# Sending eighty late weight blocks of a decoder kernel in groups of four

**Trace summary.** How to read it: one execution, slowest core, us unless ns; L and a number is a source line. 1 busy time by engine, 2 the same in 40 slices (tenths; PEclk the granted TensorE clock), 3 DMA queues, 4 the chain that set the end, 5 groups by cost and what they waited for, 6 DMA issues and landing times.

```text
span 526.2 us, 7308 instructions; the slowest of 8 cores (491.0 to 526.2 us)
## 1 busy us (share of the span) xinstructions
PE 498.3 (95%) x3058; PEld 298.8 (57%) x3058; DVE 148.8 (28%) x231; ACT 146.8 (28%) x244; POOL 29.9 (6%) x37
## 2 busy tenths in 40 slices
PE   0999997999999989999999989999999999999995
PEld 0756562653555546766666538888897333333443
DVE  2635625922423164222221551000000101001003
ACT  4334529313313242222220142233323100001003
POOL 4412100260000000000000000000000000000000
PEclk9999999999999998888888888889999888888787
DMA  7999999999999999999997999987879999999921
GB/s 221 333 345 309 334 334 341 318 343 335 305 336 342 316 331 333 344 312 338 342 315 252 280 327 347 334 275 225 252 229 291 315 341 345 308 339 345 323 91 40
DMA packets 44504, 159.01 MB, mean 302 GB/s; under 512 B 5252, under 2 KB 5510, under 8 KB 44472
## 3 DMA queue, kind: packets, MB, share of 16 engines
q1 hardware_dynamic: 44312, 158.34, 92.0%
q10 hardware_dynamic: 160, 0.21, 0.1%
HBM read 157.99 MB, written 0.54 MB: 301 GB/s over the span
## 4 chain that ended last, share of the span: by engine, by line
PE 90%; DVE 4%; ACT 3%; DMA 1%; issue 1%; SPq 0%; DVEq 0%; ACTq 0%
PE bank L839 39%; PE bank L829 12%; PE bank L830 11%; PE bank L831 11%; PE bank L976 6%; PE bank L920 3%; PE bank L1010 2%; DMA cols_sb<-in_cols 1%; DVE slot L1344 1%; PE bank L983 1%; ACT k_swap L1243 1%; PE bank L1040 1%; PE bank L840 1%; DVE slot L1338 1%; DVE k_rot L1456 1%
## 5 line engine op out<-in xcount | busy, mean ns | idle before, releaser
L839 PE MATMUL bank<-raw,h 128*64 128x512 f32 x256 | 126.0, 634 | 0.0
L840 PE MATMUL bank<-raw,h 128*64 128x512 f32 x256 | 126.0, 634 | 0.0
L839 PEld LDWEIGHTS bank<-raw,h 128*64 128x64 f32 x256 | 33.7, 143 | 63.5 <-issue 63.5
L829 PE MATMUL bank<-slot,slot 128*128 128x512 f32 x128 | 52.5, 410 | 15.8 <-DVE slot L1344 15.8
L1338 DVE SCALAR_TENSOR_TENSOR slot<-raw,cols_sb,slot 128x512 fp32r<-128x512 f32 x48 | 35.9, 790 | 64.7 <-ACT slot L1146 64.6
L830 PE MATMUL bank<-slot,slot 128*128 128x512 f32 x128 | 50.9, 398 | 0.0
L831 PE MATMUL bank<-slot,slot 128*128 128x512 f32 x128 | 50.7, 396 | 0.0
L1146 ACT ACTIVATE slot<-raw,cols_sb 128x512 fp32r<-128x512 f32 x48 | 32.0, 715 | 63.2 <-PE bank L831 56.8
L1344 DVE TENSOR_TENSOR slot<-raw,slot 128x1024 fp32r<-128x1024 f32 x24 | 30.8, 1283 | 63.6 <-ACT slot L1151 62.9
L829 PEld LDWEIGHTS bank<-slot,slot 128*128 128x128 f32 x128 | 24.6, 192 | 31.2 <-issue 24.0
L1279 ACT ACTIVATE ctx_sb<-bank,cols_sb 128x512 f32<-128x512 f32 x32 | 22.0, 688 | 60.9 <-PE bank L831 60.9
(11 more groups left out here) (171 smaller groups left out, 652.5 us busy)
## 6 DMA issues: line engine op xcount, KB each, us to landing
raw<-in_w_stream SPq DMA_DIRECT2D x291, 512.0 KB, 17.1
raw<-in_x_t SPq DMA_DIRECT2D x8, 512.0 KB, 13.9
raw<-in_w_stream SPq DMA_DIRECT2D x2, 256.0 KB, 18.0
out<-ple SPq DMA_DIRECT2D x1, 320.0 KB, 2.4
turn_sb<-in_c_turn SPq DMA_DIRECT2D x2, 128.0 KB, 15.3
table<-bias_row SPq DMA_DIRECT2D x8, 32.0 KB, 11.1
out<-ple ACTq DMA_DIRECT2D x1, 192.0 KB, 2.7
onehot<-in_c_onehot SPq DMA_DIRECT2D x1, 66.0 KB
```

The source lines that it names most:

```text
L829: pe.matmul(acc, st_hi, mv_hi, start=first, stop=False)
L839: pe.matmul(acc[0:OWN, :], st, left, start=first, stop=last)
L840: return pe.matmul(acc[OWN:P, :], st, right, start=first, stop=last)
```

**Timings so far.**

| what | value |
| --- | --- |
| median of 3 runs | 527.77 us |
| the profiled execution | 528.31 us |
| its span on the slowest core (5) | 526.2 us, granted TensorE clock 0.899 |
| spans of cores 0 to 7 | 513.0, 509.6, 494.2, 491.0, 524.6, 526.2, 493.8, 491.5 us |
| their granted clocks | 0.937, 0.940, 0.990, 0.991, 0.898, 0.899, 0.991, 0.992 |
| PE, DVE, ACT busy | 95%, 28%, 28% of the span |
| DMA | 159.01 MB at 302 GB/s |
| issue queue from 300 to 500 us, core 5: waits for PE L840, L976, L831 | 59.7, 59.7, 13.0 us |
| the same on core 2 | 58.1, 25.3, 13.1 us |
| PE of core 2 from 330 to 494 us: waits for block transfers | 4.5 us in 9 waits |

**Reference program.**

```python
def reference(x, p, g_mix, w_in, w_a, w_b, w_out, g_ple, w_ple_gate, w_ple_proj, rel_bias, g_final):
    B, S, _ = x.shape                      # 1, 512; D_MODEL 2048
    h = rms_norm(x, g_mix[0])
    proj = h @ w_in[0]
    q_a, k_a, v_a, z_a, q_b, k_b, v_b, z_b, g_a, g_b = jnp.split(proj, split_at, axis=-1)
    y_a = moba_attention(q_a, k_a, v_a, rel_bias) * jax.nn.silu(z_a)
    y_b = retention(q_b, k_b, v_b) * jax.nn.silu(z_b)
    merged = jax.nn.sigmoid(g_a) * (y_a @ w_a[0]) + jax.nn.sigmoid(g_b) * (y_b @ w_b[0])
    x = x + merged @ w_out[0]
    hp = rms_norm(x, g_ple[0])
    x = x + jax.nn.sigmoid(hp @ w_ple_gate[0]) * (p[0] @ w_ple_proj[0])
    return rms_norm(x, g_final)
```

**Patch.** Of the last 88 blocks the first 80 are sent as 20 groups of four. A group is one transfer of 2 MB. In DRAM the 16 KB of each partition lie in one piece (a second input array, arranged on the host), and in SBUF they fill four neighbouring slots whose first number is a multiple of four, below slot 32. A group is issued when all four slots are empty, and all its blocks wait for the one transfer. The last 8 blocks stay single.

```diff
+GROUPED, SINGLE_END, TOGETHER = 80, 8, 4
...
+QUEUED = [e[1] for e in QUEUE if e[0] in BLOCKS]
+FIRST_GROUPED = len(QUEUED) - SINGLE_END - GROUPED
+
+LEADS = {QUEUED[n]: QUEUED[n:n + TOGETHER] for n in range(FIRST_GROUPED, FIRST_GROUPED + GROUPED, TOGETHER)}
+LED_BY = {s: first for first, group in LEADS.items() for s in group[1:]}
...
             fits = [place for place in free if place[0] not in until or
-                    used_at[s] < until[place[0]]]
+                    used_at[LEADS[s][-1] if s in LEADS else s] < until[place[0]]]
+            if s in LEADS:
+                at = {slot: (slot, former) for slot, former in fits if slot < NAT_SLOT}
+                groups = [[at[slot + i] for i in range(TOGETHER)] for slot, _ in fits
+                          if slot % TOGETHER == 0 and all(slot + i in at for i in range(TOGETHER))]
+                if not groups:
+                    return
+                for block, place in zip(LEADS[s], groups[0]):
+                    queue.pop(0)
+                    free.remove(place)
+                    lands[block] = place
+                continue
...
+    groups = [over_groups(f"group{i}", [P, TOGETHER * STEP]) for i in range(NAT_SLOT // TOGETHER)]
...
         def landing(s):
-            return raw_landed[LANDS[s][0]], 16 * LANDINGS[s]
+            lead = LED_BY.get(s, s)
+            return raw_landed[LANDS[lead][0]], 16 * LANDINGS[lead]
...
                     s = e[1]
+                    if s in LED_BY:
+                        continue
                     slot_empty(LANDS[s][1])
+                    if s in LEADS:
+                        for other in LEADS[s][1:]:
+                            slot_empty(LANDS[other][1])
+                        semaphore, _ = landing(s)
+                        group = (W_OF[(kind,) + e[2:]] - (len(WEIGHTS) - SINGLE_END - GROUPED)) // TOGETHER
+                        sp.dma_start(groups[LANDS[s][0] // TOGETHER][:, :], w_grouped[group]).then_inc(semaphore, 16)
+                        continue
```

More of the change, by code:

```diff
@@ L408 @@
 LANDS, HIGHS = share_slots()
-LANDINGS = {s: 1 + sum(LANDS[t][0] == LANDS[s][0] for t in before) for before, s in
+LANDINGS = {s: 1 + sum(LANDS[t][0] == LANDS[s][0] and t not in LED_BY for t in before) for before, s in
             ((order[:i], s) for order in [[e[1] for e in QUEUE if e[0] in BLOCKS]] for i, s in enumerate(order))}
@@ L447, in shape_constants, with hybrid_block @@
             "c_cols": cols, "c_halves": halves}
-def hybrid_block(nc, w_stream, x_t, p_own, cols, g_final, rel_bias, c_onehot, c_mask, c_turn,
+def hybrid_block(nc, w_stream, w_grouped, x_t, p_own, cols, g_final, rel_bias, c_onehot, c_mask, c_turn,
                  c_halves, out):
@@ L489, in hybrid_block @@
     landing_slots(x_at, 4 * STEP * NAT_SLOT, NAT_SLOT)
+    over_groups = overlay(x_at, 4 * STEP * NAT_SLOT)
+    groups = [over_groups(f"group{i}", [P, TOGETHER * STEP]) for i in range(NAT_SLOT // TOGETHER)]
     k_rot, k_at = place("k_rot", [P, 4, S])
@@ L647, in raw_of @@
         def raw_of(s):
-            return raw[LANDS[s][0]][:, :]
+            slot = LANDS[s][0]
+            if s in LED_BY or s in LEADS:
+                return groups[slot // TOGETHER][:, slot % TOGETHER * STEP:(slot % TOGETHER + 1) * STEP]
+            return raw[slot][:, :]
         def landing(s):
-            return raw_landed[LANDS[s][0]], 16 * LANDINGS[s]
+            lead = LED_BY.get(s, s)
+            return raw_landed[LANDS[lead][0]], 16 * LANDINGS[lead]
         def raw_wait(eng, s):
@@ L747, in _ @@
                     else:
-                        src = w_stream[W_OF[(kind,) + e[2:]]]
+                        w = W_OF[(kind,) + e[2:]]
+                        src = w_stream[w if w < len(WEIGHTS) - SINGLE_END - GROUPED else w - GROUPED]
                     semaphore, _ = landing(s)
@@ L1609 @@
     p = given["p"][0, 0]
+    weights = stream_blocks(given["w_in"][0], given["w_a"][0], given["w_b"][0], given["w_out"][0],
+                            given["w_ple_gate"][0], given["w_ple_proj"][0])
+    first, last = len(WEIGHTS) - SINGLE_END - GROUPED, len(WEIGHTS) - SINGLE_END
     shared = {
-        "w_stream": stream_blocks(given["w_in"][0], given["w_a"][0], given["w_b"][0], given["w_out"][0],
-                                  given["w_ple_gate"][0], given["w_ple_proj"][0]),
+        "w_stream": np.concatenate([weights[:first], weights[last:]]),
+        "w_grouped": np.ascontiguousarray(weights[first:last].reshape(-1, TOGETHER, P, STEP).transpose(0, 2, 1, 3)
+                                        ).reshape(-1, P, TOGETHER * STEP),
         "x_t": np.ascontiguousarray(x.T.reshape(KT // 2, 2, P, S).transpose(0, 2, 1, 3).reshape(KT // 2, P, STEP)),
```

**Forecast.** The prediction took the slowest core as bound by TensorE until its last weights. A stream 12.4 to 18.6 us later, less 9 us slack, costs PE 3 to 9 us; with part regained, about +2 us: 530 us, range 516 to 543 us.

**After the run.** The edit cost 1.3% of the run time.

The changed kernel took 535.11 us (median of 10 runs, 533.75 to 539.28), the kernel before 528.37 us in the same job. The ratio is 1.0129 with a 95% interval of 1.0085 to 1.0174: about 6.8 us slower, clear of the noise and under 2%. The profiled execution took 534.7 us, its slowest core is number 7 with a span of 532.6 us; it stands beside core 5 of before with 526.2 us. Which clock the slowest core is granted differs from run to run, and its time with it, so further down spans are compared between cores of like granted clock. (The 292 weight blocks are 291 transfers and one sent in two halves; the 293 given further up counts that last block twice.)

A forecast was written before the change was run, and what follows sets the result against it.

The forecast's parts named there:

- The path, and the sign: Slowest core, bound by TensorE until its last weights: a later stream eats the slack and PE loses time, about +2 us.
- The delay of the stream: Weight stream: 8 to 12 blocks fewer ahead near 407 us, so it ends 12.4 to 18.6 us later, near 517 to 523 us.
- the high slots that stand idle: Late in the program: groups can use only the 32 lowest of 40 slots, so eight slots stand idle.
- fours that are partly empty: Low slots late in the program: groups need aligned fours all empty, estimated to lose four more blocks of room.
- The slack: End of the stream: last transfer lands near 504 us, PE's last block near 514 us, so some 9 us to spare.
- What comes back: After PE's loss of 3 to 9 us: part is regained, leaving a sum of about +2 us.
- the last eight single blocks: End of the stream: these blocks find the eight high slots empty, regaining part of PE's loss; no separate size given.
- The clock: Waiting core: it may be granted a better clock, regaining part of PE's loss; no separate size given.
- Faster pieces as the way to the other side: Transfers: 16 KB pieces outpace 4 KB, stream catches up; with the quickest run's clock, 513 us. Faster by over 2%: chance 0.07.

**Why the prediction was right, and which terms missed.**

The main cause of the measured outcome: a group needs four neighbouring, aligned slots that are all empty, and when the groups begin no such four is. The issue queue stood still for 32.8 us, the DMA ran empty from 350 to 370 us (share 0.01), and the weights arrived 20 us later. Adding the rule of neighbours and alignment to a kernel that already waits for any four of the low slots, with no large transfer, cost 10.5 us on cores at a low clock (527.0 to 537.5 us) and 11.1 us on cores at full clock (504.2 to 515.3 us). It is the largest part and not the only one: waiting for four slots at once and leaving eight slots idle had by then put off the end of the stream by some 12 us as well (504 us before, in another job, and 516.5 us), which at a low clock the slack hid.

**The path, and the sign: right.** I had the slowest core bound by PE with some slack to the stream, and a later stream that eats the slack. The time went up by 1.3%, to 535.1 us; I had said 530 us, with 516 to 543 us as the range and within 2% as the likeliest.

**The delay of the stream: near.** I had 12.4 to 18.6 us, from 8 to 12 blocks of 1.55 us; the stream's end moved from about 504 to about 524 us.

**Its parts: one too large, one too small, one missing.** I put eight blocks (12.4 us) down to the high slots that stand idle, and four (6.2 us) to fours that are partly empty. With each rule added in turn, the stream of one core of the slower ones ended at 504 us (before, in another job), at 509 us when four slots of any kind are waited for at once, at 516.5 us when they must be low ones, and at 528.5 us when they must be neighbouring and aligned. So waiting for four at once took some 5 us, which I had left out, the idle slots 7.5 us where I had 12.4, and neighbouring, aligned fours 12 us, twice what I had. The order of slots says the same: the room for the first seven groups is 20 to 25 blocks where any four of the low slots have 28 to 32, five to nine blocks fewer each time. The large transfers gave back about 3.5 us. In time the parts look otherwise, since the slack hides what comes first: at a low clock the idle slots cost 0.2 us, on cores at 0.92 to 0.96 7.8 us, and at full clock 4.1 us.

**The slack: too small.** I took PE's last weights to be used at 514 us, from a window in which PE was busy for 8.59 of the 14 us from 512 us on. The row doesn't give that: 8.59 us from 512 us on would last until 520.6 us, and the last matmul with weights began at 519.1 us. From the end of the stream at 504 us to there are about 15 us, of which about 1.5 us remain after the change (524 to 525.5 us), so some 13.5 us could be eaten, where I had 9. 20 - 13.5 = 6.5 us; the spans of the two slowest cores differ by 6.4 us.

**What comes back: put too high.** Delay less slack gave 3 to 9 us, and I took that down to 2 us for the last eight single blocks and for a better clock; 6.8 us were measured. The single blocks brought nothing that can be seen, since the DMA was full (share 0.99 from 500 to 520 us). That 3 to 9 us holds the measured figure is in part luck: the delay (20 us) and the slack (13.5 us) were both larger than I had, and the two errors work against each other.

**The clock: not shown to have helped by way of the waits.** The slowest core after the change was granted 1.00 (the level of 2.4 GHz) from 420 to 440 us, where PE was busy throughout and had not yet waited for a group. In a second job the same kernel has a core that stayed at 0.81 behind the same hole; its span is 534.9 us against 532.6 us (windows of both, the first job and then the second; busy by engine, PE clock, DMA share, GB/s):

```profile
420.00:440.00 20.00, 20.00 (x108) 7.38 (x106) 3.23 (x5) 0.60 (x1) 0.00 (x0) 1.00 0.99 335
460.00:480.00 20.00, 14.81 (x61) 4.22 (x56) 1.38 (x2) 0.72 (x2) 0.00 (x0) 0.91 1.01 353
```

```profile
420.00:440.00 20.00, 20.00 (x80) 6.38 (x78) 2.07 (x3) 0.60 (x1) 0.00 (x0) 0.81 0.99 330
460.00:480.00 20.00, 19.60 (x78) 6.04 (x76) 1.38 (x2) 0.72 (x2) 0.00 (x0) 0.81 0.99 341
```

At 1.00 PE waits, at 0.81 it is busy for most of that time, and both end with the stream. So once the stream is late the clock is worth little: cores at 0.92 to 0.96 and at 0.88 to 0.91 lie 12.0 us apart before (514.8 and 526.8 us) and 1.5 us after (533.8 and 535.3 us). What raised the clock of the one core stays open. The two slowest cores of the profiles are not at one clock either (0.899 and 0.927); cores at 0.88 to 0.91 in one job lost 8.5 us (526.8 to 535.3 us).

**Faster pieces as the way to the other side: real, but too small, and the step against it was wrong.** I had written that the slowest core can't gain from faster transfers. That held only while the stream was ahead of PE; behind the hole every core waits for the stream, and one transfer of 2 MB in place of four of 512 KB gave back 2.2 us on low-clock and 3.1 us on full-clock cores (337 against 327 GB/s). It is a fifth to over a quarter of what neighbouring, aligned fours took. That the four blocks of a group land together, up to 4.6 us late for the first, was not measured alone; the difference above contains it.

**What to carry to other kernels.**

Before several transfers are joined into one, read from the order of slots when the joined place is empty, not when as many places are: in a ring that single blocks have filled in mixed order, the first pass of neighbours comes free late, and a queue that issues in order holds everything behind it back. Compare that wait with the time of what is still under way. Slots laid out so that neighbours are freed one after another should shorten it; that was not tried here. When DMA is already full, look at the slots and the lead of the stream before the size of a transfer: here size was worth 3% of the rate, and the slots and the hole 20 us of stream.

A cost in time depends on the slack that is left when it comes. Read what each rule does to the end of the stream, and not only to the time: two rules here put it off by 12 us and cost a low-clock core 0.2 us, and the third, of the same size, cost 10.5 us.

**What the runs showed that I had not expected.**

A change that delays the stream by 20 us on the slowest core cost 6.8 us of time. The rest was slack that the page's DMA line doesn't show. The cores at full clock have less of it and lost 11.4 us in one job (500.8 to 512.2 us), and those at 0.92 to 0.96 lost 19.0 us (514.8 to 533.8 us), where those at 0.88 to 0.91 lost 8.5 us: so the slowest core alone is a poor gauge of such a change. The spans at full clock scatter by 2 to 6 us within a kernel.
